# First attention of a two-block layer: two key blocks merged into one probability block per head, values plus a masked difference of values

**Profiler page.** One profiled execution on the slowest core, in us unless ns is written; L12 is line 12 of the kernel. 1 busy time (PEld: TensorE's weight loads), 2 busy tenths in 40 slices (PEclk: granted clock), 3 DMA queues, 4 the chain that ended last, 5 costly groups with the idle time before them and its releaser, 6 DMA issues.

```text
span 1593.6 us, 21761 instructions
## 1 busy us (share of the span) xinstructions
PE 1579.3 (99%) x8015; PEld 1301.1 (82%) x8015; DVE 888.2 (56%) x1837; ACT 811.8 (51%) x1686; POOL 676.1 (42%) x569
## 2 busy tenths in 40 slices
PE   9999999999999999999999999999999999999998
PEld 7788888888888778898777788888888888888886
DVE  4257657674357766458554441423345464876675
ACT  5456766763334355454444456444466664344561
POOL 5553433436676304575111035544444436664022
PEclk9999999999999999999999999999999999999999
DMA  9454655656888878858999848654654324625762
GB/s 342 130 178 96 157 125 155 160 118 147 192 203 184 226 236 273 217 190 184 247 257 294 212 144 287 192 140 136 164 151 129 103 80 138 153 80 150 246 239 106
DMA packets 139382, 285.39 MB, mean 179 GB/s; under 512 B 11227, under 2 KB 17820, under 8 KB 138604
## 3 DMA queue, kind: packets, MB, share of 16 engines
q1 hardware_dynamic: 85660, 164.49, 31.3%
q0 software_dynamic: 31664, 81.70, 25.3%
q10 hardware_dynamic: 21952, 37.81, 7.4%
HBM read 259.01 MB, written 92.06 MB: 220 GB/s over the span
## 4 chain that ended last, share of the span: by engine, by line
PE 94%; DMA 2%; ACT 1%; issue 1%; DVE 1%; POOL 1%; SPq 0%; POOLq 0%; DVEq 0%; ACTq 0%
PE acc L718 15%; PE acc L720 15%; PE acc L719 14%; PE acc L734 4%; PE acc L736 4%; PE acc L735 4%; PE turn L1194 3%; PE acc L886 2%; PE acc L888 2%; PE acc L887 2%; PE sc L886 2%; PE sc L887 2%; PE sc L888 2%; PE turn L886 2%; PE turn L887 2%; PE turn L888 2%
## 5 line engine op out<-in xcount | busy, mean ns | idle before, releaser
L1932 POOL TENSOR_TENSOR w_lo<-w_raw,w_hi 128x512 fp32r<-128x512 f32 x341 | 510.6, 1506 | 655.7 <-ACT w_hi L1317 654.6
L1317 ACT ACTIVATE w_hi<-w_raw 128x512 fp32r<-128x512 f32 x565 | 354.1, 629 | 457.1 <-PE acc L720 181.4
L718 PE MATMUL acc<-w_hi,setA_hi 128*128 128x512 f32 (+1 forms) x820 | 330.5, 403 | 0.5 <-ACT stage L1331 0.4
L720 PE MATMUL acc<-w_hi,setA_lo 128*128 128x512 f32 (+1 forms) x820 | 315.9, 385 | 0.0
L719 PE MATMUL acc<-w_lo,setA_hi 128*128 128x512 f32 (+1 forms) x820 | 314.8, 384 | 0.0
L2347 DVE TENSOR_TENSOR w_lo<-w_raw,w_hi 128x512 fp32r<-128x512 f32 x224 | 154.2, 697 | 138.2 <-ACT w_hi L1317 137.9
L720 PEld LDWEIGHTS acc<-w_hi,setA_lo 128*128 128x128 f32 x820 | 153.9, 188 | 31.5
L718 PEld LDWEIGHTS acc<-w_hi,setA_hi 128*128 128x128 f32 x820 | 154.4, 188 | 26.2 <-issue 2.1
L719 PEld LDWEIGHTS acc<-w_lo,setA_hi 128*128 128x128 f32 x820 | 154.7, 189 | 24.1
L734 PE MATMUL acc<-setA_hi,w_hi 128*128 128x512 f32 x256 | 101.9, 398 | 0.0
L736 PE MATMUL acc<-setA_lo,w_hi 128*128 128x512 f32 x256 | 99.9, 390 | 0.0
(11 more groups left out here) (551 smaller groups left out, 3250.3 us busy)
## 6 DMA issues: line engine op xcount, KB each, us to landing
w_raw<-in_swa_w_in SPq DMA_DIRECT2D x35, 1024.0 KB, 7.2
w_raw<-in_w_in SPq DMA_DIRECT2D x32, 1024.0 KB, 5.6
w_raw<-sum_out SPq DMA_DIRECT2D x64, 256.0 KB, 4.5
sum_k<-in_w_in POOLq DMA_DIRECT2D x24, 512.0 KB, 6.5
sum_out<-in_swa_w_out POOLq DMA_DIRECT2D x24, 512.0 KB, 7.9
sum_v<-in_w_in POOLq DMA_DIRECT2D x24, 512.0 KB, 8.2
w_raw<-in_w_in SPq DMA_DIRECT2D x48, 256.0 KB, 5.6
sum_out<-in_w_out POOLq DMA_DIRECT2D x24, 512.0 KB, 6.6
```

The lines of the kernel that those rows point to most:

```text
L718: mm(acc[t][:, 0:cols], hi[:, kc, rows], wh, start=(k == 0), stop=False)
L720: last = mm(acc[t][:, 0:cols], lo[:, kc, rows], wh, start=False, stop=(k == K - 1))
L1317: nc.scalar.activation(w_at(f)[0], raw_of(f), ACT.Copy).then_inc(done, 1)
L1932: nc.gpsimd.tensor_tensor(lo, raw_of(f), hi.bitcast(F32), ALU.subtract).then_inc(s_lo, 1)
```

**Timings so far.**

| what | value |
|---|---|
| median of 3 runs | 1595.19 us (1594.98 to 1595.71) |
| the profiled execution's own time | 1595.47 us |
| its span | 1593.6 us |
| TensorE matmul busy | 1579.3 us (99%), granted clock 0.999 of full speed |
| TensorE weight load busy | 1301.1 us (82%) |
| VectorE busy | 888.2 us (56%) |
| ScalarE busy | 811.8 us (51%) |
| GpSimd busy | 676.1 us (42%) |
| chain that ended last | PE 94%, DMA 2%, ACT, issue, DVE and POOL 1% each |

**Computes.**

```python
dist = qi + L - kj                      # qi: 0..127, kj: 0..255 (block before, own block)
in_band = (dist >= 0) & (dist < SWA_WINDOW)     # SWA_WINDOW = L = 128

def one_block(args):
    j, qj = args
    start = j * L
    kb = lax.dynamic_slice_in_dim(k_pad, start, 2 * L, axis=1)
    vb = lax.dynamic_slice_in_dim(v_pad, start, 2 * L, axis=1)
    s = jnp.einsum('bqhgd,bkhd->bhgqk', qj, kb).astype(jnp.float32) * scale + bias
    valid = in_band & (start - L + kj >= 0)
    s = jnp.where(valid, s, -jnp.inf)
    m = jnp.maximum(jnp.max(s, axis=-1, keepdims=True), sink)
    p = jnp.exp(s - m)
    p = p / (jnp.sum(p, axis=-1, keepdims=True) + jnp.exp(sink - m))
    return jnp.einsum('bhgqk,bkhd->bqhgd', p.astype(vb.dtype), vb)

return (o * jax.nn.silu(gate)) @ w_out
```

**Patch.** Only the first attention and the first output projection are touched. For query blocks with two key blocks, VectorE now takes the smaller of the two negated scores at each offset (the one that the mask leaves), so that exponential, scaling, transpose and copy work on 128 columns a head and not on 256. The values are then applied as p times the own block's values, plus p under the strict mask c > q (`above`) times the difference between the values of the block before and the own block's (`v_step`); VectorE makes the masked copy `pT_before`, once per unit that has a block before. In the output projection the two splits of the second half of the sums are cut in four pieces each, spread over four row tiles, on ScalarE and VectorE. A semaphore is reused under another name.

```diff
@@ turn_p, values (TensorE)
                 for h in range(2):
-                    for c in range(1 if j == 0 else 0, 2):
-                        last = nc.tensor.transpose(turn[0][:, (2 * h + c) * P:(2 * h + c + 1) * P],
-                                                   p_w[:, n % 3, h, c * P:(c + 1) * P], ident[:])
+                    last = nc.tensor.transpose(turn[0][:, h * P:(h + 1) * P], p_w[:, n % 3, h, 0:P], ident[:])
                 last.then_inc(s_tr, 1)
...
                 pe.wait_ge(s_pT, g * UNITS + (hp + 1) * NT)
+                pe.wait_ge(s_before, befores(g * UNITS + (hp + 1) * NT))
...
-                for c in (0, 2, 1, 3):
-                    keys, end = slice(c * 256, min(c * 256 + 256, 7 * P)), min(c * P + 256, S)
-                    for h in range(2):
-                        last = mm(o_ps[h * HD:(h + 1) * HD, c * P:end], vg[:, c], pT[:, h, keys],
-                                  start=(c == 0), stop=(c == 3))
+                for b in range(NT):
+                    for h in range(2):
+                        last = mm(o_ps[h * HD:(h + 1) * HD, b * P:(b + 1) * P], vg[:, b], pT[:, h, b * P:(b + 1) * P],
+                                  start=(b == 0), stop=False)
+                for b in range(1, NT):
+                    for h in range(2):
+                        last = mm(o_ps[h * HD:(h + 1) * HD, b * P:(b + 1) * P], v_step[:, b - 1], pT_before[:, h, b * P:(b + 1) * P],
+                                  start=False, stop=(b == NT - 1))
@@ weigh, keep_pT (ScalarE)
-                first = P if u % NT == 0 else 0
                 for h in range(2):
-                    last = nc.scalar.activation(p_w[:, n % 3, h, first:], sm[:, u % 2, h, first:], ACT.Exp,
+                    last = nc.scalar.activation(p_w[:, n % 3, h], sm[:, u % 2, h], ACT.Exp,
                                                 bias=negm[:, u % 2, h:h + 1], scale=-1.0, accum_out=den[:, u % 2, h:h + 1])
...
-                first = P if j == 0 else 0
-                nc.scalar.activation(pT[:, :, j * 256 - P + first:j * 256 + P],
-                                     turn[0][:].rearrange("p (h k) -> p h k", h=2)[:, :, first:256], ACT.Copy).then_inc(s_pT, 1)
+                nc.scalar.activation(pT[:, :, j * P:(j + 1) * P],
+                                     turn[0][:, 0:256].rearrange("p (h q) -> p h q", h=2), ACT.Copy).then_inc(s_pT, 1)
@@ the output projection (ScalarE; VectorE's split_s_lo_part likewise, at 9 to 12 and 23 to 26 for 8 and 22)
+            def split_s_part(half, m):
+
+                dst, rows = (sx_hi, sy_hi)[half], slice(2 * half, 2 * half + 2)
+                last = nc.scalar.activation(dst[:, :, 4 + m], sums_of["out1"][:, rows, m], ACT.Copy)
+                if m == 3:
+                    last.then_inc(s_shi, 1)
...
                 make_hi(B["out1"] + p)
-                if p == 9:
-                    split_s("out1", 1, "x")
-                if p == 23:
-                    split_s("out1", 1, "y")
+                if 6 <= p < 10:
+                    split_s_part(0, p - 6)
+                if 20 <= p < 24:
+                    split_s_part(1, p - 20)
@@ soften, denominators, keep_before (VectorE)
                 for h in range(2):
                     head = 2 * hp + h
-                    last = V.tensor_tensor_reduce(sm[:, u % 2, h, first:256], sc[h][:, first:256],
+                    dst = s_both[:, h] if first == 0 else sm[:, u % 2, h, 0:P]
+                    last = V.tensor_tensor_reduce(dst, sc[h][:, first:256],
                                                   bias[:, head, first:], -1.0, sink_g[:, head:head + 1],
                                                   ALU.add, ALU.min, negm[:, u % 2, h:h + 1])
+                if first == 0:
+                    after(dve, last)
+                    last = V.tensor_tensor(sm[:, u % 2, :, 0:P], s_both[:, :, 0:P], s_both[:, :, P:256], ALU.min)
                 last.then_inc(s_m, 1)
...
-                n, first = g * UNITS + u, P if u % NT == 0 else 0
-                rows = p_w[:, n % 3, :, first:256]
-                V.tensor_tensor(rows, rows, rden[:, u % 2].unsqueeze(2).to_broadcast([P, 2, 256 - first]), ALU.mult).then_inc(s_scaled_p, 1)
+                rows = p_w[:, (g * UNITS + u) % 3, :, 0:P]
+                V.tensor_tensor(rows, rows, rden[:, u % 2].unsqueeze(2).to_broadcast([P, 2, P]), ALU.mult).then_inc(s_scaled_p, 1)
+
+            def keep_before(g, u):
+                j = u % NT
+                if j == 0:
+                    return
+                if j == 1:
+                    dve.wait_ge(s_pv, 4 * g + u // NT + EARLY)
+                dve.wait_ge(s_pT, g * UNITS + u + 1)
+                V.tensor_tensor(pT_before[:, :, j * P:(j + 1) * P], pT[:, :, j * P:(j + 1) * P],
+                                above[:].unsqueeze(1).to_broadcast([P, 2, P]), ALU.mult).then_inc(s_before, 1)
...
                         V.tensor_copy(vg[:].unsqueeze(2), v_nat[:, :, bass.ds(g, 1)])
+                        V.tensor_tensor(v_step[:].unsqueeze(2), v_nat[:, 0:NT - 1, bass.ds(g, 1)],
+                                        v_nat[:, 1:NT, bass.ds(g, 1)], ALU.subtract)
...
                     if 0 <= H - 11 < UNITS:
                         soften(g, H - 11)
+                    if 0 <= H - 14 < UNITS:
+                        keep_before(g, H - 14)
```

More of the change, by code:

```diff
@@ L158, in build @@
         bias = over("bias", [P, GROUP, 256], B_HI)
-        p_w = over("p_w", [P, 3, 2, 256 + 1], B_HI + 8192)
-        sm = over("sm", [P, 2, 2, 256 + 1], B_HI + 14368)
+        p_w = over("p_w", [P, 3, 2, P + 1], B_HI + 8192)
+        s_both = over("s_both", [P, 2, 256], B_HI + 11328)
+        above = over("above", [P, P], B_HI + 32128)
+        sm = over("sm", [P, 2, 2, P + 1], B_HI + 14368)
         qT_a = over("qT_a", [P, GROUP // 2, S], B_HI + 18496, F32R)
@@ L165, in build @@
         kT_lo = over("kT_lo", [P, S], B_HI + 28736, F32R)
+        v_step = over("v_step", [P, NT - 1, HD], B_HI + 30784)
         o_T = over("o_T", [P, KC, S], B_LO)
@@ L194, in build @@
         vg = sb("vg", [P, NT, HD])
-        pT, P_W = place("pT", [P, 2, NT * 256])
+        pT, P_W = place("pT", [P, 2, S])
+        pT_before, _ = place("pT_before", [P, 2, S])
         gain_qk = over("gain_qk", [P, 2, HD], P_W + 4096)
@@ L344, in build @@
         s_tr, s_pT, s_pv, s_o = sem("s_tr"), sem("s_pT"), sem("s_pv"), sem("s_o")
-        s_scaled_p, s_r_row = sem("s_scaled_p"), sem("s_r_row")
+        s_scaled_p, s_before = sem("s_scaled_p"), sem("s_before")
         s_silu, s_og = sem("s_silu"), sem("s_og")
@@ L533, in meta_window, with befores @@
             return metaT[:, unit:unit + FULL // META].rearrange("p a b -> p (a b)")
+        def befores(units):
+            return (NT - 1) * (units // NT) + max(units % NT - 1, 0)
         def head_T(b, h):
@@ L798, in _ @@
                 if k == 12:
-                    pe.wait_ge(s_r_row, 1)
+                    pe.wait_ge(s_rel, 2)
                     for t in range(NT):
                         last = mm(turn[0][:, t * P:(t + 1) * P], ones[:], r_diag[:, t], start=True, stop=True)
-                    last.then_inc(s_r_row, 1)
+                    last.then_inc(s_rel, 1)
             def q_turn(g, b):
@@ L834, in turn_p @@
                 else:
-                    pe.wait_ge(s_pT, g * UNITS + u)
+                    pe.wait_ge(s_pT, n)
                 for h in range(2):
-                    for c in range(1 if j == 0 else 0, 2):
-                        last = nc.tensor.transpose(turn[0][:, (2 * h + c) * P:(2 * h + c + 1) * P],
-                                                   p_w[:, n % 3, h, c * P:(c + 1) * P], ident[:])
+                    last = nc.tensor.transpose(turn[0][:, h * P:(h + 1) * P], p_w[:, n % 3, h, 0:P], ident[:])
                 last.then_inc(s_tr, 1)
@@ L1407, in _ @@
                 if k == 13:
-                    act.wait_ge(s_r_row, 2)
-                    nc.scalar.activation(r_row[:], turn[0][:], ACT.Copy).then_inc(s_r_row, 1)
+                    act.wait_ge(s_rel, 3)
+                    nc.scalar.activation(r_row[:], turn[0][:], ACT.Copy).then_inc(s_rel, 1)
             act.wait_ge(s_kn, 2)
@@ L1977, in _ @@
             root(r_x[:], ss_x[:], NT, ROOT_X)
+            nc.gpsimd.memset(above[:], 1.0).then_inc(s_ident, 1)
+            pool.wait_ge(s_ident, 4)
+            nc.gpsimd.affine_select(out=above[:], in_=above[:], compare_op=ALU.is_gt, fill=0.0, base=0,
+                                    pattern=[[-1, P]], channel_multiplier=1).then_inc(s_ident, 1)
             for k in range(KC):
@@ L2196, in soften @@
                 hp, first = u // NT, P if u % NT == 0 else 0
-                V.tensor_copy(sm[:, u % 2, :, 256:257], sink_g[:, 2 * hp:2 * hp + 2].unsqueeze(2))
+                V.tensor_copy(sm[:, u % 2, :, P:P + 1], sink_g[:, 2 * hp:2 * hp + 2].unsqueeze(2))
                 for h in range(2):
                     head = 2 * hp + h
```

(26 more changed lines are left out.)

**Effect.** About level: a run takes 0.50% more time than it did.

| what | before | after |
|---|---|---|
| median | 1595.09 us (4 runs, 1594.63 to 1595.71) | 1603.32 us (4 runs, 1602.51 to 1604.56) |
| ratio to before | | 1.0050, 95% interval 1.0038 to 1.0063 |
| span of the profiled execution | 1593.6 us | 1602.2 us |
| TensorE idle, span less matmul busy | 14.3 us | 26.2 us |

The kernel became slower by 8.2 us, where 6.4 us faster was forecast.

A forecast was written before the change was run, and what follows sets the result against it. The prediction took the kernel to be bound by TensorE, busy for 99% of the span. Its terms: 1595.2 - 10.6 (transposes) + 1.6 (values) + 5.6 (VectorE lag) - 3.0 (splits) = 1588.8 us, range 1581 to 1599.

The forecast's parts named there:

- TensorE is the bound: Whole kernel: TensorE busy 99% of the span, never idle in the first attention, so each instruction removed there shortens the end.
- 96 transposes less: First attention, TensorE: 48 of 64 units lose two of four transposes, four taking 0.44 us; 10.6 us saved.
- The values cut in 28 records of 128 columns: Attention's product with the values: same columns cut finer, taken as column-bound, 0.1 us for each of 16 head pairs, 1.6 us more.
- The rival that a short record costs as much as the mean record of before: Values: 0.108 us a record, 20.8 us more in place of 1.6, time 1608 us; any slower result given 0.16.
- The two waits of the output projection: Output projection: sum splits cut in four should remove TensorE's waits of 1.6 and 1.4 us, 3.0 us saved.
- VectorE's extra work, 0.60 us a unit: Attention: VectorE lags until the next values step and scores wait, 0.35 us a head pair, 5.6 us more in all.
- The rival that VectorE is simply too full: Attention, the prediction's own theory: 0.60 us more VectorE work a unit causes the gaps, whoever runs beside it; no separate chance given.
- The rival that the minimum lengthens the loop from scores to scores: Attention, rival from the experiments: TensorE waits for the minimum; bank given back earlier, gaps below 3 us, 1584 to 1588; no chance given.

**Why the prediction was wrong.**

The change made the kernel 8.2 us slower (1595.1 to 1603.3 us) because VectorE's operations in the attention collide with GpSimd. The new masked product, the new minimum of the two score halves and the scaling all read two tensors from SBUF; while GpSimd subtracts two SBUF tensors for the weights' low parts, such an operation stands still, and takes up to 1.5 us for 0.43. Where the minimum is held, the next scores on TensorE wait for it; where the masked product is held, VectorE has no pause behind it to catch up in, and the scores after the next minimum start late. 12 gaps of about 1.12 us and 4 of 0.85 came of it. With GpSimd writing zeros there, and so reading nothing, the changed kernel took 1587.8 us, 15.5 us less; the same edit left the kernel before where it was (1595.0 us).

- That TensorE is the bound and its work counts at full price: right. It had no gap before the scores in the kernel before (0.1 us in all), and each matmul that went or came shows in the stage's length.
- 96 transposes less, 10.6 us: right. The time between starts fell by 10.5 us.
- The values cut in 28 records of 128 columns, 1.6 us more: too dear, it was 0.3. The rival that a short record costs as much as the mean record of before, 0.108 us, is refuted: they came at 0.06 us each, by columns.
- The two waits of the output projection, 3.0 us less: right. With the splits alone, and the attention as before, the kernel took 1590.8 us, 4.2 us less (interval 2.4 to 5.6), and both waits were gone.
- VectorE's extra work, 0.60 us a unit, by which VectorE would need 2.4 us to TensorE's step of 2.1 and lag, priced at 5.6 us of waiting: this is the term that failed, in size and in mechanism. The waits came to 23.3 us, 19.6 of gaps before the scores and 3.7 because the first scores matmul after a wait costs 0.22 us and not 0.12. The estimate took 0.43 us for every operation of 256 elements, which is the undisturbed time. In the changed kernel 12 of the 48 masked products took 1.5 us, 4 minima 1.0 and 4 scalings 1.3, each one begun while GpSimd's subtraction ran and ended 0.28 to 0.29 us behind it.

```profile
L2241 DVE TENSOR_TENSOR pT_before<-pT,above x48: 411/422/1517, 127.0 to 375.2; 128x256 f32<-128x256 f32 x48
```

This line of the masked product's own view, durations in ns as least, median and most, is the mark of it: the median is the undisturbed time, the most is three and a half times that. The trace of the kernel before held the warning: its copy of two elements a row, 0.17 us alone, took 0.65 with GpSimd running, and 0.35 in the mean. It was harmless there, since VectorE was waiting for the scores anyway.

Without collisions the size of the estimate came near, but in part by luck. With GpSimd only writing, 5.0 us of gaps and 3.6 of dearer first matmuls stay, 8.6 us for 5.6. They come in 36 late starts of the scores, and ahead of 24 of these VectorE had itself just waited 0.30 us or more for the scores: it did not lag under its work, the way from scores through the row minima and the new minimum to the next scores had become too long. Only ahead of the other 12 did it run without a pause, as the estimate had it. What the estimate missed altogether is the other 14.7 us, the collisions (19.7 us of gaps less 5.0). That the kernel without them, 1587.8 us, lies close to the forecast 1588.8 is luck too: the waits were 3.0 us dearer, the values 1.3 cheaper and the splits worth 1.2 more.

The rival that VectorE is simply too full, whoever runs beside it, is refuted as the main cause by the run with GpSimd writing: VectorE kept all its added operations, and 5.0 of 19.7 us of gaps stayed. Leaving out the masked product, 20 us of work, gave 1597.8 us, no better than the 1597.5 us with the product kept and its input read from PSUM, so that it is not held. In both, the scaling was held in its place, 16 long ones for 4, and ended 0.28 to 0.29 us after GpSimd's subtraction, and 13 us of gaps stayed; that is why neither came down to 1588, and why the two do not tell what the product's work costs by itself. The rival that the minimum lengthens the loop from scores to scores is refuted as the main cause: with the bank given back ahead of the minimum the kernel took 1596.9 us, 6.5 us less, and 12 gaps of 0.79 us stayed.

The Trainium skill states this in the page "SBUF — State Buffer", section "Who interferes with whom": a VectorE instruction with two SBUF inputs contends with a GpSimd instruction that reads SBUF, not with one that only writes it, and the second to start is blocked until the first is through. The trace agrees on each point: the masked product that began 0.14 us after GpSimd's subtraction took 1.51 us, none of those that read one input from PSUM took over 0.43, and none of the operations beside GpSimd's writes did. The other order agrees too, though it hardly shows: where the minimum had started 0.20 us ahead, in 16 cases, GpSimd's subtraction took 1.37 us for its usual 1.29, but it ended 1.14 to 1.15 us after the minimum did. On either side, then, the later operation got only about its first 0.15 us done before the other ended (0.43 less 0.28, 1.29 less 1.14).

How much the minimum, the masked product and the scaling each add to the 8.6 us without collisions was not tried.

**What to carry to other kernels.**

Before work is moved from TensorE to VectorE beside a busy GpSimd, count the operations that read two tensors from SBUF (here a small copy was held as well), and look at the spread of durations of such an operation, not at its median: one that is long only while GpSimd runs is a collision, and each costs what is left of GpSimd's operation as soon as VectorE's spare time is used up. To take one operation out of the collision moved it to the next such operation in VectorE's order, so the whole row must be freed (an input from PSUM, or GpSimd's work in another form or at another time). A change that joins an independent gain to a loss is best timed in parts: the sum splits alone were 4.2 us faster than the kernel before.

**What the runs showed of the hardware.**

- A VectorE operation of 256 elements with two SBUF inputs, held by GpSimd, ended 0.28 to 0.29 us after GpSimd's operation in 20 of 20 cases; alone it takes 0.43 us.
- Where such an operation of VectorE had started first, GpSimd's subtraction of 512 elements a row ended 1.14 to 1.15 us after it in 16 of 16 cases; alone it takes 1.29 us.
- With one input from PSUM it took at most 0.43 us in 48 cases, 20 of them beside GpSimd's subtraction; with two SBUF inputs beside GpSimd's writes, also at most 0.43 us, in 32 cases, 16 of them begun while GpSimd wrote.
- Float32 matmul records of 128 columns, each with its own weight load of 64 columns, came every 0.06 us (1.68 us for 28), which is about what 128 columns cost where 512 cost 0.23 us; the mean record of before, 0.108 us, was no guide.
- After a wait of TensorE on VectorE, the first matmul of the scores (256 columns) cost 0.22 us, without one 0.12.
